# A two-layer decoder with 32 experts per layer on one core: expert outputs accumulated in PSUM on top of the residual rows, and the rows' SBUF space as a tenth place for weights

## The edit

The residual rows are put into four PSUM banks (4 to 7) by matmuls with the identity matrix, in the place of the seven unread groups, and the spread results of all 16 pairs are accumulated on top of them; VectorE's additions go. After the last pair, VectorE and ScalarE copy two tiles each back to `xr`. All other expert work shares the remaining four banks, which alternate between pairs (`work_bank`). In SBUF, `xr` and `hT` now lie side by side, and as neither is needed while the experts run, the 16 KB per partition are a tenth place, `D`, for weight chunks. It takes the tenth chunk of a layer first, once the rows are in PSUM (`x_saved`) and the normalised rows are made (`hn2_ready`). The bank numbers of a few small results change as well.

```diff
...
-    order, swaps = ["C", 1, 4, "A", 2, 3, 0, 5, "B"], [(), (6,), (5,), (4,), (3,), (2,), (1,), (3, 5), (), (), ()]
+    order, swaps = ["C", 1, 4, "A", 2, 3, 0, 5, "B", "D"], [(), (6,), (5,), (4,), (3,), (2,), (1,), (3, 5), (), ()]
...
-PLACES = list(range(SLOTS)) + ["A", "B", "C"]
+PLACES = list(range(SLOTS)) + ["A", "B", "C", "D"]
...
-LAST_BANK = [[6, 7], [0, 1]]
-COMB_BANK = [6, 7, 0, 1]
+SUM_BANK = 4
+
+
+def work_bank(r, i):
+
+    return 2 * (r % 2) + i
...
-        xr = sb("xr", [P, TT, D])
+        xr_hT = sb("xr_hT", [P, TT * D + KD * T])
+        xr = xr_hT[:, 0:TT * D].rearrange("p (t d) -> p t d", t=TT)
         hn = sb("hn", [P, TT, D])
-        hT = sb("hT", [P, KD, T])
+        hT = xr_hT[:, TT * D:TT * D + KD * T].rearrange("p (c t) -> p c t", c=KD)
...
-        chunk_at.update({"A": vq[:, 0:CHUNK], "B": gT[:, :, :].rearrange("p c t -> p (c t)"), "C": qkT[:, 0:CHUNK]})
+        chunk_at.update({"A": vq[:, 0:CHUNK], "B": gT[:, :, :].rearrange("p c t -> p (c t)"), "C": qkT[:, 0:CHUNK],
+                         "D": xr_hT[:, :]})
...
+                if m == "D":
+                    return x_saved, l + 1
...
                             sp.wait_ge(*place_used(l, p, i))
+                            if 6 * p + i == PLACE_OF.index("D"):
+                                sp.wait_ge(hn2_ready, l * TT + TT)
                             pair_chunk(l, p, i)
...
-                    act.activation(act_gate, ps[:, 2, :], ACT.Silu).then_inc(silu_done, 1)
+                    act.activation(act_gate, ps[:, work_bank(r, 0), :], ACT.Silu).then_inc(silu_done, 1)
                     act.wait_ge(hidT_psum, r + 1)
-                    act.activation(hidT.rearrange("p f s -> p (f s)"), ps[:, 2, :], ACT.Copy).then_inc(hidT_sb, 1)
+                    act.activation(hidT.rearrange("p f s -> p (f s)"), ps[:, work_bank(r, 0), :], ACT.Copy).then_inc(hidT_sb, 1)
...
-                        act.activation(down_hi[h], ps[:, 4 + h, :], ACT.Copy,
+                        act.activation(down_hi[h], ps[:, work_bank(r, 1 - h), :], ACT.Copy,
                                        scale=slot_gate[:, :]).then_inc(down_hi_ready, 1)
...
+                act.wait_ge(comb_psum, l + 1)
+                for t in range(TT):
+                    act.activation(xr[:, t, 512:2 * 512], ps[:, SUM_BANK + 2 * t + 1, :], ACT.Copy).then_inc(x_back_act, 1)
...
                     dve.scalar_tensor_tensor(out=lg_g[:, t, :], in0=ps[:, 4 + t, 0:G],
                                              scalar=rstd[:, NORM2 + t, 0:1], in1=bias[:, 0:G], op0=ALU.mult,
-                                             op1=ALU.add)
+                                             op1=ALU.add).then_inc(logits_read, 1)
...
-                        dve.tensor_tensor(xg[:, cs, :], ps[:, k, :].rearrange("p (c s) -> p c s", c=4),
+                        dve.tensor_tensor(xg[:, cs, :], ps[:, work_bank(r, k), :].rearrange("p (c s) -> p c s", c=4),
...
-                                      ps[:, 3, :].rearrange("p (q c) -> p c q", c=KF), ALU.mult).then_inc(hid_ready, 1)
+                                      ps[:, work_bank(r, 1), :].rearrange("p (q c) -> p c q", c=KF), ALU.mult).then_inc(hid_ready, 1)
...
-                        dve.tensor_reduce(slot_gate[half, :], ps[half, 4, T + 2 * e:T + 2 * e + 2], AX.X, ALU.add)
-                    dve.tensor_copy(spread, ps[:, 4, 0:T]).then_inc(spread_sb, 1)
+                        dve.tensor_reduce(slot_gate[half, :], ps[half, work_bank(r + 1, 1), T + 2 * e:T + 2 * e + 2],
+                                          AX.X, ALU.add)
+                    dve.tensor_copy(spread, ps[:, work_bank(r + 1, 1), 0:T]).then_inc(spread_sb, 1)
...
-                        dve.scalar_tensor_tensor(out=down_lo[h], in0=ps[:, 4 + h, :], scalar=slot_gate[:, :],
+                        dve.scalar_tensor_tensor(out=down_lo[h], in0=ps[:, work_bank(r, 1 - h), :], scalar=slot_gate[:, :],
...
-                def add_pair(r):
-                    for g in range(4):
-                        t, h = g // 2, g % 2
-                        dve.wait_ge(comb_psum, 4 * r + (g + 1))
-                        xh = xr[:, t, 512 * h:512 * (h + 1)]
-                        dve.tensor_tensor(xh, xh, ps[:, COMB_BANK[g], :], ALU.add).then_inc(comb_added, 1)
-
-                def add_last(r):
-                    for h in range(2):
-                        for t in range(TT):
-                            dve.wait_ge(comb_psum, 4 * r + (2 * h + t + 1))
-                            xh = xr[:, t, 512 * h:512 * (h + 1)]
-                            dve.tensor_tensor(xh, xh, ps[:, LAST_BANK[h][t], :], ALU.add).then_inc(comb_added, 1)
-
                 def pair(p, first, last):
                     r = l * NP + p
-                    if not first:
-                        add_pair(r - 1)
                     dve.wait_ge(spread_psum, r + 1)
...
-                add_last(l * NP + NP - 1)
+                dve.wait_ge(comb_psum, l + 1)
+                for t in range(TT):
+                    dve.tensor_copy(xr[:, t, 0:512], ps[:, SUM_BANK + 2 * t, :]).then_inc(x_back_dve, 1)
+                dve.wait_ge(x_back_act, l * TT + TT)
...
-                for _ in range(7):
-                    group(ps[:, 1, 0:3 * P], [(ident[:, :], mask[:, :])])
+                for t in (1, 0):
+                    if t == 0:
+                        pe.wait_ge(logits_read, l * TT + TT)
+                    for h in range(2):
+                        last = mm(ps[:, SUM_BANK + 2 * t + h, :], ident[:, :], xr[:, t, 512 * h:512 * (h + 1)],
+                                  start=True, stop=False)
+                last.then_inc(x_saved, 1)
                 pe.wait_ge(chosen_ready, l + 1)
                 ch = chosen[:, :, :, :].rearrange("p t g e -> p (t g e)")
-                mm(ps[:, 6, 0:TT * E], tri_strict_r[:, :], ch, start=True, stop=False)
-                mm(ps[:, 6, E:TT * E], ones_r[:, :], ch[:, 0:E], start=False, stop=True).then_inc(pos_psum, 1)
-                group(ps[:, 7, 0:E], [(ones_r[:, :], ch[:, 0:E]), (ones_r[:, :], ch[:, E:2 * E])]).then_inc(count_psum, 1)
...
-                        last = group(ps[:, k, P * j:P * (j + 1)],
+                        last = group(ps[:, work_bank(r, k), P * j:P * (j + 1)],
...
-                        for c, done_c in both(2 + i, [(xg[:, c, :], ws[c]) for c in range(KD)]):
+                        for c, done_c in both(work_bank(r, i), [(xg[:, c, :], ws[c]) for c in range(KD)]):
...
-                                combine(r - 1, p)
+                                combine(r - 1, 0, False)
+                                combine(r - 1, 1, False)
                             for t in range(TT):
-                                group(ps[:, 4, P * t:P * (t + 1)], [(pick[:, t, :], ident_r[:, :])])
-                            group(ps[:, 4, T:T + 4],
+                                group(ps[:, work_bank(r + 1, 1), P * t:P * (t + 1)], [(pick[:, t, :], ident_r[:, :])])
+                            group(ps[:, work_bank(r + 1, 1), T:T + 4],
                                   [(pick[:, t, :], gate_parts[:, t, bass.ds(2 * p, 2), :].rearrange("p e k -> p (e k)"))
                                    for t in range(TT)]).then_inc(spread_psum, 1)
 
                     if not last:
-                        if not first:
-                            pe.wait_ge(comb_added, 4 * r)
                         gather(r + 1, 0)
                     pe.wait_ge(hid_ready, r + 1)
...
-                                done = mm(ps[half, 4 + h, :], hidT[:, f, half], w[:, e, c, 512 * h:512 * (h + 1)],
+                                done = mm(ps[half, work_bank(r, 1 - h), :], hidT[:, f, half], w[:, e, c, 512 * h:512 * (h + 1)],
...
                     if last:
-                        combine_last(r, 0)
-                        combine_last(r, 1)
+                        combine(r, 0, True)
+                        combine(r, 1, True).then_inc(comb_psum, 1)
                         if l < L - 1:
                             for _ in range(11):
-                                group(ps[:, 2, 0:3 * P], [(ident[:, :], mask[:, :])])
-
-                def combine_last(r, h):
-
-                    if h == 0:
-                        pe.wait_ge(comb_added, 4 * r)
+                                group(ps[:, 0, 0:3 * P], [(ident[:, :], mask[:, :])])
+
+                def combine(r, h, stop):
+
                     pe.wait_ge(down_sb, 2 * r + h + 1)
                     for t in range(TT):
-                        group(ps[:, LAST_BANK[h][t], :],
-                              [(spread[:, P * t:P * (t + 1)], part[h])
-                               for part in (down_hi, down_lo)]).then_inc(comb_psum, 1)
-
-                def combine(r, after):
-
-                    if after > 1:
-                        pe.wait_ge(comb_added, 4 * r)
-                    pe.wait_ge(down_sb, 2 * r + 2)
-                    for g in range(4):
-                        t, h = g // 2, g % 2
```

(28 more changed lines are left out.)

## What the kernel has to compute

```python
def hierarchical_moe(h, ...):            # h: [256, 1024], 4 groups of 8 experts, FF = 512
    ...                                  # top-1 group, then top-2 experts inside it -> gate[t, g, e]
    out = jnp.zeros_like(h)
    for g in range(N_GROUPS):
        a = jnp.einsum('td,edf->tef', h, w_gate[g])
        u = jnp.einsum('td,edf->tef', h, w_up[g])
        hid = jax.nn.silu(a) * u * gate[:, g, :, None]
        out = out + jnp.einsum('tef,efd->td', hid, w_down[g])
    return out

def reference(x, ...):
    for l in range(DEPTH):               # DEPTH = 2
        ...
        x = x + (g_a * ya + g_f * yf) @ w_o[l]
        h2 = rms_norm(x, ln2_g[l]).reshape(b * s, dm)
        x = x + hierarchical_moe(h2, ...).reshape(b, s, dm)
    return x
```

## Baseline

| what | value |
|---|---|
| time, median of 3 runs | 1381.34 us (1381.0 to 1381.35) |
| profiled execution: its own time, span | 1384.16 us, 1382.4 us |
| TensorE (PE) busy | 1318.9 us, 95% of the span |
| VectorE (DVE) busy | 557.1 us, 40% |
| ScalarE (ACT) busy | 303.8 us, 22% |
| moved by DMA | 465.59 MB, mean 337 GB/s |
| the residual additions (line 1090, 120 of them) | 74.4 us busy, 682 ns each |

### Profiler output for the unedited kernel

One profiled execution on the slowest core, in us unless ns is written; L12 is line 12 of the kernel. 1 busy time (PEld: TensorE's weight loads), 2 busy tenths in 40 slices (PEclk: granted clock), 3 DMA queues, 4 the chain that ended last, 5 costly groups with the idle time before them and its releaser, 6 DMA issues.

```text
span 1382.4 us, 17054 instructions
## 1 busy us (share of the span) xinstructions
PE 1318.9 (95%) x7251; PEld 786.8 (57%) x7251; DVE 557.1 (40%) x1046; ACT 303.8 (22%) x490; POOL 71.0 (5%) x62
## 2 busy tenths in 40 slices
PE   4999999999999999999889999999999999999997
PEld 3878997445444544444368799964544454445442
DVE  5766764232223222322177675742222222222222
ACT  4546542000000010000145464320010001000000
POOL 1430000000000000000024200000000000000000
PEclk9999999999999999999999999999999999999999
DMA  7551449999999999999945334499999999999996
GB/s 233 191 183 63 183 148 400 389 422 420 421 421 421 421 421 422 421 421 422 412 160 182 123 122 183 188 369 421 422 420 421 422 421 421 421 421 421 421 421 257
DMA packets 88484, 465.59 MB, mean 337 GB/s; under 512 B 11058, under 2 KB 12116, under 8 KB 39252
## 3 DMA queue, kind: packets, MB, share of 16 engines
q1 hardware_dynamic: 88404, 464.43, 82.7%
HBM read 463.37 MB, written 1.05 MB: 336 GB/s over the span
## 4 chain that ended last, share of the span: by engine, by line
issue 51%; PE 32%; DMA 7%; POOL 3%; SPq 2%; POOLq 2%; DVE 1%; DVEq 0%; ACT 0%
PE ps L1447 12%; PE ps L1192 7%; PE ps L1504 6%; DMA vq<-in_w_exp_up_dram 5%; POOL rstd L500 3%; DMA ring<-in_w_exp_gate_dram 2%; PE ps L1206 2%; SPq L390 2%; PE ps L1208 2%; PE ps L1207 2%; POOLq L499 2%; PE ps L1283 0%; PE ps L1491 0%; DVE ring_split L723 0%; PE ps L1346 0%
## 5 line engine op out<-in xcount | busy, mean ns | idle before, releaser
L1447 PE MATMUL ps<-ring,qkd 128*64 128x512 f32 x1248 | 279.4, 595 | 10.1 <-DMA ring<-in_w_exp_gate_dram 9.2
L1447 PEld LDWEIGHTS ps<-ring,qkd 128*64 128x64 f32 x1248 | 87.0, 137 | 179.4 <-issue 160.4
L1504 PE MATMUL ps<-ring,qkT 128*64 128x512 f32 x800 | 179.0, 596 | 1.5 <-ACT qkT L631 1.4
L1206 PE MATMUL ps<-ring_split 128*128 128x256 f32 (+1 forms) x448 | 153.0, 342 | 3.1 <-DVE ring_split L723 2.4
L1090 DVE TENSOR_TENSOR xr<-xr,ps 128x512 f32<-128x512 f32 x120 | 74.4, 682 | 195.6 <-PE ps L1192 195.6
L1208 PE MATMUL ps<-ring_split 128*128 128x256 f32 (+1 forms) x448 | 147.4, 329 | 0.0
L1207 PE MATMUL ps<-ring_split 128*128 128x256 f32 (+1 forms) x448 | 147.3, 329 | 0.0
L1192 PEld LDWEIGHTS ps<-pT_split,hn 128*128 128x128 f32 x1024 | 119.1, 192 | 26.0 <-issue 26.0
L1081 DVE SCALAR_TENSOR_TENSOR qkT_split<-ps,slot_gate,qkd_split 128x512 fp32r<-128x512 f32 x64 | 48.0, 751 | 206.7 <-ACT qkd_split L636 206.7
L723 DVE TENSOR_TENSOR ring_split<-ring,ring_split 128x2048 fp32r<-128x2048 f32 (+1 forms) x60 | 127.5, 2143 | 4.1 <-ACT ring_split L528 4.0
L1192 PE MATMUL ps<-pT_split,hn 128*128 128x128 f32 x1024 | 127.7, 278 | 1.5 <-DVE pT_split L1051 1.5
(11 more groups left out here) (238 smaller groups left out, 1449.3 us busy)
## 6 DMA issues: line engine op xcount, KB each, us to landing
ring<-in_w_exp_down_dram SPq DMA_DIRECT2D x50, 2048.0 KB, 25.9
ring<-in_w_exp_gate_dram SPq DMA_DIRECT2D x42, 2048.0 KB, 23.9
ring<-in_w_exp_up_dram SPq DMA_DIRECT2D x36, 2048.0 KB, 27.3
ring<-in_w_in_dram SPq DMA_DIRECT2D x20, 2048.0 KB, 8.0
qkT<-in_w_exp_gate_dram SPq DMA_DIRECT2D x12, 2048.0 KB, 26.0
gT<-in_w_exp_up_dram SPq DMA_DIRECT2D x10, 2048.0 KB, 22.9
qkT<-in_w_exp_up_dram SPq DMA_DIRECT2D x10, 2048.0 KB, 24.4
vq<-in_w_exp_gate_dram SPq DMA_DIRECT2D x10, 2048.0 KB, 24.3
```

Of the source, the lines that this page charges most:

```text
L1206: mm(out_ap, a_hi, b_hi, start=(i == 0), stop=False)
L1447: last = mm(ps[half, bank, :], a[:, half], b[e], start=(i == 0), stop=(i == len(parts) - 1))
L1504: done = mm(ps[half, 4 + h, :], hidT[:, f, half], w[:, e, c, 512 * h:512 * (h + 1)], start=(f == 0), stop=(f == KF - 1))
```

## Forecast, written ahead of the run

The prediction took the expert stage to be bound by weight transfers, not TensorE: 1381.3 us before, less 5.2 us of transfer standstills in two layers, plus 0.3 us for the tail, gives 1376.4 us, range 1373.5 to 1380 us.

## Measured

The edit hardly moved the run time (-0.33%).

| | before | changed |
|---|---|---|
| time, median of 20 runs each | 1383.55 us (1381.0 to 1390.09) | 1379.93 us (1378.06 to 1381.56) |
| ratio, 95% interval | | 0.9967 (0.9958 to 0.9977) |
| profiled execution: own time, span | 1384.16, 1382.4 us | 1379.89, 1378.2 us |
| PE, DVE busy | 1318.9, 557.1 us | 1317.4, 483.1 us |

The changed kernel is faster by 0.33%, which is 4.6 us of 1383.6 (3.2 to 5.8 us by the interval). The two medians lie only 3.6 us apart; the ratio and its interval are not the quotient of the medians, and where this text gives a gain without more words, it is the one by the ratio. The three times of before that stood ahead of the prediction (1381.34 us) lie at the fast end of what its 20 runs show.

A forecast was written before the change was run, and what follows sets the result against it.

The forecast's parts named there:

- Main cause: Start of each layer's experts: a tenth place's 5.0 us chunk covers transfer standstills of 2.8 and 2.4 us, gaining 5.2 us.
- the additions taken off VectorE don't count: Expert stage: additions leaving VectorE lie off the path that sets the end; no gain was counted for them.
- TensorE doesn't set the end: Expert stage: a pair takes TensorE 27.5 us, its six chunks 29.9 us at 421 GB/s, so TensorE waits for weights.
- The time the tenth place comes free: Layer 1's expert start: row matmuls done by about 920 us, 9 us ahead of the transfer gap at 929.
- The tail: Kernel end: four additions go, four matmuls and two copies per engine come, about 2.2 us either way; 0.3 us allowed.

## Looking back

### Why the prediction was right

The prediction took 4.9 us off the kernel before and named 1376.4 us, within 1373.5 to 1380 us. Measured were 4.6 us (3.2 to 5.8 by the interval) and 1379.93 us. The gain came out as forecast, and by the mechanism that the prediction named; that the absolute time stayed inside the range, by 0.07 us, was luck.

- **Main cause, and it held.** The prediction said that the expert stage is bound by its weight transfers and that a tenth place fills the moment at which they stand still. A pair of experts takes 27.5 us of TensorE work against 29.9 us for the transfer of its six chunks, 12.58 MB at 421 GB/s. Once per layer, as the experts began, all nine places (SBUF buffers of one 2048 KB chunk each) were full and none was free again, and the transfers lost 2.8 us in layer 0 and 2.4 us in layer 1. The tenth place takes a chunk 8 us after the ninth, long before the first gate matmuls free another place, and both standstills vanish. With the tenth place left unused and all the rest of the change kept, they came back and the ratio was 1.0001 (0.9986 to 1.0016); with ten places but the tenth filled only once the first gates were half done, 1.0005 (0.9988 to 1.0022). With the chunk in time it is 0.9967 (0.9958 to 0.9977). In the two profiled executions the expert stages got shorter by 2.52 and 2.24 us, against 2.8 and 2.4 forecast; another 0.74 us came in the two fronts, which the prediction did not have and no run explains.
- **That the additions taken off VectorE don't count** held. Its busy time fell from 557.1 to 483.1 us, yet with nine places this alone gave nothing that shows, as the ratio of 1.0001 says.
- **That TensorE doesn't set the end** held. With half of the combine matmuls left out, 25 us less of TensorE work, the median fell by another 1.1 us only, and the transfers kept their 421 GB/s. The Trainium skill, page "DMA: Bandwidth & Descriptors", section "Bandwidth", puts the ceiling of the fabric into SBUF at 435 GB/s and a 16 MB transfer by a single core, issued from GpSimd, at 425 GB/s. The trace agrees: its 421 GB/s, issued from the sync engine, is 1% below the latter.
- **The time the tenth place comes free** was put at about 920 us in layer 1, which is 7.4 us after the ninth chunk of the kernel before (912.64). In the changed kernel it was 7.9 us after the ninth chunk (909.38 to 917.27).
- **The tail was mis-sized.** The prediction allowed 0.3 us for the end of the kernel, where four additions give way to four matmuls and two copies per engine. From the start of the last chunk's matmuls to the end of the span it grew by 1.30 us (22.73 to 24.03). Before, two of the four last additions ran while TensorE finished, and the store was issued 0.5 us after the last one (1377.12 and 1377.60 us). Now no copy starts before all combine matmuls are done, and behind VectorE's own copies stands its wait for ScalarE's, ahead of the register loads and the branch of the overflow path: the store is issued 1.38 us after VectorE's last copy (1.37 us in two more kernels that kept the wait). With that wait gone and all four copies on VectorE it was 0.13 us; the wait alone was not taken out. The Trainium skill, page "PSUM — Partial Sum Buffer", section "Engine vs sequencer instructions", tells engine instructions from those that run on the sequencer, and says that the sequencer waits only until earlier instructions are dispatched to the engine, not until they are done. The traces agree: before, the first register load for the branch ran at 1376.40 us, when an addition that lasted until 1377.12 us was still to come. At the end of layer 0 the same tail cost TensorE nothing that shows: the second half of the last combine started 2.79 us sooner (692.38 to 689.59), and the next layer's first transposes 2.76 us sooner (702.33 to 699.57).
- **One term was missing.** The seven unread matmul groups had overrun the router: they held TensorE until 238.2 us in layer 0, when its choice of experts was ready at 237.3. Behind the row matmuls it turned to that choice at 237.1 us, as soon as it was ready, and in the changed kernel the first gates come 1.0 and 0.5 us sooner after the ninth chunk than before, counted in layers 0 and 1 (13.8 and 13.95 us against 14.8 and 14.5). That fits the shorter standstill with nine places, 1.9 and 1.6 us instead of 2.8 and 2.4, which about paid for the longer tail there. With the tenth chunk in place there is no standstill for it to shorten.
- **The absolute time came out 3.5 us above the forecast.** 2.2 us of that is the start: the 1381.34 us were the fast end of a wide spread, as 20 runs of the kernel before reach from 1381.0 to 1390.1 us with a median of 1383.55. The other 1.3 us is the gain by the medians, 3.6 us instead of 4.9. The gain, not the level, was what the rows could tell.

### What to carry to other kernels

Where a stage is bound by transfers, look in slices of one or two microseconds for the moment at which they stand still, and ask which release ends it; one more buffer is worth what it fills there, and as a deeper stock later on it was worth nothing that shows here. Work taken off an engine that doesn't set the end was worth the memory that it freed, not its own time. A semaphore wait ahead of register loads and a branch put their time behind the wait (1.38 us from the last copy to the store instead of 0.13), so at the end of a chain it is worth trying to place it as late as it can go.

### What the runs showed of the hardware that I had not expected

With the tenth place filled early, the times no longer follow TensorE's clock. Each run lists its mean granted clock. In the kernel before, the longer runs are those with the lower clock: of 23 runs taken beside the last experiments, the fastest took 1381.12 us at 0.994, the slowest 1389.71 us at 0.987, and time and clock are correlated with -0.96 (with the tenth place unused, and with it filled late, -0.95 over 12 runs each). Over the 20 runs of the changed kernel, at 0.987 to 0.992, the times stay within 3.5 us and the correlation is -0.05. With three extra unread groups in the changed kernel, 12 runs spread over 5.3 us (1377.23 to 1382.51) with a correlation of -0.30, so not all of its spread is gone.

Two profiles show how. Both had the clock at its lower level, 1.2 GHz, through 918 to 924 us of layer 1. First the kernel before with the three extra groups, then the changed kernel with all copies on VectorE (us, busy us of PE, PEld, DVE, ACT, POOL; PEclk, DMA share, GB/s):

```profile
918.00:924.00 6.00, 6.00 (x13) 3.68 (x14) 3.64 (x21) 3.66 (x4) 0.00 (x0) 0.50 1.00 414
```

```profile
912.00:918.00 6.00, 3.93 (x12) 1.66 (x10) 4.42 (x26) 3.05 (x4) 0.00 (x0) 0.97 1.02 429
918.00:924.00 6.00, 5.77 (x27) 5.80 (x28) 3.79 (x21) 0.00 (x0) 0.00 (x0) 0.50 1.00 418
```

In the first, the gates came 18.1 us after the ninth chunk (16.7 us in layer 0, where the clock was higher), and the transfers stood still for 5.9 us. In the second, where TensorE had been busy for 3.9 of the 6 us before the fall, the first release came 19.5 us after the ninth chunk (909.13 to 928.61 us) instead of the 17.6 us of the changed kernel (909.38 to 927.02), and the transfers ran on from 903 to 960 us:

```profile
GB/s 104 322 426 431 431 421 410 404 426 431 426 431 426 404 426 415 421 437 421 415 410 421 426 431 410 410 431 421 431 426 415 404 410 426 426 437 421 410 410 431
```

So before, what delayed the first gates of a layer, the clock included, lengthened the standstill; now about 3 us of it are absorbed (with the three extra groups in the changed kernel, layer 0's first gates came 3.5 us later, 17.35 us after the ninth chunk instead of 13.84, and 0.5 us of transfer was lost). That the clock alone makes the spread of the kernel before is the reading of these correlations and two profiles; no run set the clock by itself, and what moves the clock from run to run stays open.
